# Values as the weight operand, gates over summed outputs, and VectorE making the remainders, in a hybrid attention layer

## What was changed

1. A dilated head's values become the weight operand, 128 columns (high and low halves), and the transposed probabilities move, high and low side by side (`pT`, 256 columns): one matmul for each key block in place of two. The product comes out transposed; ScalarE copies parts of it to the other half of the partitions, VectorE adds the parts in two steps, and multiplies by the gate. ScalarE scales the gate by the inverse denominators, and TensorE transposes it ahead of the second head's values.
2. VectorE makes the remainders (`w_lo`) of all units from `dv0` to four units past `dk5`, and GpSimd none of those.
3. The addition of the key mask to the bias tables (`mask_tables`, two of 128 x 704) moves from GpSimd to VectorE, to step 15 of the section, ahead of the section's evacuation.
4. The sums go to the split for the projection without the former transpose; that split moves to the first unit of the next dk section.

```diff
@@ -166,7 +166,7 @@
 
 GATES, DV_ENDS = [f"g{c}" for c in range(4)], [END[f"dv{s}"] for s in range(3)]
 BY_DVE = [name in ("q0", "mt") or i % 2 == 1 and name[0] == "w" or name in GATES and (i % 4 == 1 or u - 1 in DV_ENDS)
-          or u > END["dk5"] + AHEAD and u % 2 == 1 for u, (name, i) in enumerate(UNITS)]
+          or FIRST["dv0"] <= u <= END["dk5"] + AHEAD or u > END["dk5"] + AHEAD and u % 2 == 1 for u, (name, i) in enumerate(UNITS)]
 
 LO_COUNT = [sum(BY_DVE[v] == BY_DVE[u] for v in range(u + 1)) for u in range(NU)]
 
@@ -231,9 +231,9 @@
 
 LAST_PAIR = {FIRST["o2"] + 3 * s // 2: s for s in range(KT - 1)}
 
-GATE_AT = {END["g0"] - 1: 0, END["g1"] - 1: 1, **{UNITS.index((f"dk{g}", 0)): g + 1 for g in range(1, 6)}, FIRST["o2"]: 7, max(LAST_PAIR): 8}
-MIX_TURNS = {UNITS.index(("dv2", 5)): 0, UNITS.index(("dv2", 6)): 1, **{UNITS.index((f"dk{g}", 1)): g + 1 for g in range(1, 6)},
-             FIRST["o2"] + 1: 7, max(LAST_PAIR) + 2: 8}
+GATE_AT = {END["g0"] - 1: 0, END["g1"] - 1: 1, UNITS.index(("dk1", 0)): 2}
+MIX_TURNS = {UNITS.index(("dv2", 5)): 0, UNITS.index(("dv2", 6)): 1, UNITS.index(("dk1", 1)): 2}
+MIX_SPLITS = {**MIX_TURNS, **{UNITS.index((f"dk{g}", 0)): g + 1 for g in range(2, 6)}, FIRST["o2"]: 7, max(LAST_PAIR): 8}
 O_COPIES = {("o3", O3_FIRST + 1): "o0", ("o3", O3_FIRST + 2): "o1", ("o3", O3_FIRST + 3): "o2"}
 O_SQUARES = {("o3", O3_FIRST + 2): "o0", ("o3", O3_FIRST + 3): "o1", ("o3", O3_FIRST + 4): "o2"}
 
@@ -407,8 +407,7 @@
                 over_v = sb("over_v", [P, KB, N_DIL, 2 * DH], F32, ph1)
             vhl = sb("vhl", [P, KB, N_DIL, 2 * DH], F32R, ph)
             sc = sb("sc", [P, 2, KB * P], F32, ph)
-            pT_hi = sb("pT_hi", [P, KB, P], F32R, ph)
-            pT_lo = sb("pT_lo", [P, KB, P], F32R, ph)
+            pT = sb("pT", [P, KB, 2, P], F32R, ph)
             tab = sb("tab", [P, 2, KEYS], F32, ph)
             qT_hi = sb("qT_hi", [P, P], F32R, ph)
             qT_lo = sb("qT_lo", [P, P], F32R, ph)
@@ -426,6 +425,9 @@
         wpost = [over_h[:, c // 2, c % 2 * 8:c % 2 * 8 + 8, KEYS:TOK_A] for c in range(4)]
         at_a = mix[:, :].rearrange("p (b c) -> p b c", b=NBLK // 2)
 
+        pT_hi, pT_lo = pT[:, :, 0, :], pT[:, :, 1, :]
+        o_sum = [mix[:, X_GLA + 3 * P * n:X_GLA + 3 * P * n + P] for n in range(2)]
+        o_moved = [mix[:, X_GLA + 3 * P * n + P:X_GLA + 3 * P * (n + 1)] for n in range(2)]
         acc, xsq0, xsq = mix[:, 0:SEQ], mix[:, SEQ:D], [at_b[:, 2 * n:2 * n + 2, :].rearrange("p b c -> p (b c)") for n in range(X_TMP)]
         ms = [mrows[j % 2][:, :] for j in range(len(HALVES))]
         lrn, diag, invk = e1[0:2 * 32, :], e2, qnat[:, 0:KEYS]
@@ -471,7 +473,7 @@
         q_turned, q_hi, q_lo, logits, negmax_done, exps, p_turned, p_hi, p_lo, o_done, den_done, o_half, head_done = sems(
             "q_turned", "q_hi", "q_lo", "logits", "negmax_done", "exps", "p_turned", "p_hi", "p_lo", "o_done", "den_done", "o_half", "head_done")
         at_hi_done, at_lo_done, gate_w_in, hi_pool, gated = sems("at_hi_done", "at_lo_done", "gate_w_in", "hi_pool", "gated")
-        at_hi_early, at_lo_early, half_least = sems("at_hi_early", "at_lo_early", "half_least")
+        at_hi_early, at_lo_early, part_done = sems("at_hi_early", "at_lo_early", "part_done")
         tab_landed = sems("tab_landed0", "tab_landed1")
         tab_ready, twins_set, twin_exp, carried = sems("tab_ready", "twins_set", "twin_exp", "carried")
 
@@ -518,6 +520,10 @@
             slot = RAW_SLOT[u][0]
             n = 8 + slot - RAW
             return w_lo[:, slot, :] if slot < RAW else vhl[:, n // 2, n % 2 * 4:n % 2 * 4 + 4, :].rearrange("p h c -> p (h c)")
+
+        def turned(r):
+
+            return o_sum[(r - 3) % 2] if r > 2 else ps[:, ROUND_BANK[r], 0:ROUNDS[r][1] * P]
 
         def mixed(hi, b, n=1):
 
@@ -662,12 +668,6 @@
                         src = src.rearrange("a (p n) -> (a p) n", n=pitch - 1)[:, 0:n]
                         pool.dma_start(tab[:, hd, c:c + n], src).then_inc(tab_landed[hd], 16)
 
-            def mask_tables(g):
-
-                for hd in range(2):
-                    pool.wait_ge(tab_landed[hd], 32 * (g + 1))
-                    pool.tensor_tensor(tab[:, hd, :], tab[:, hd, :], pad[:, :], ALU.add).then_inc(tab_ready, 1)
-
             pool.memset(ident[:, :], 0.0).then_inc(ident_set, 1)
             pool.memset(rel_sb[:, :], 1.0).then_inc(rel_set, 1)
             pool.wait_ge(ident_set, 1)
@@ -685,9 +685,6 @@
                         pool.wait_ge(bias_spread, 16 * 4 * N_DIL)
                         load_tables(0)
                         pool.dma_start(pad[:, :], pad_row[0:1, :].to_broadcast([P, KEYS])).then_inc(pad_in, 16)
-                    if name == "dv2" and k == 14:
-                        pool.wait_ge(pad_in, 16)
-                        mask_tables(0)
                     for h, stage in GLA_AT.get((u, k), ()):
                         if stage == G_SUMS and h + 1 < N_GLA:
                             pool.wait_ge(g_z, h + 1)
@@ -696,8 +693,6 @@
                     if name in ATT_IN and ATT_IN[name][0] == "dil" and ATT_IN[name][1] < PAIR5:
                         if k == 6:
                             load_tables(ATT_IN[name][1] + 1)
-                        if k == 13:
-                            mask_tables(ATT_IN[name][1] + 1)
 
         @block.scalar
         def _(act):
@@ -936,6 +931,20 @@
                             m, b0, nb = turns(kind, n, t)
                             act.wait_ge(p_turned, m + 1)
                             act.activation(pT_hi[:, b0:b0 + nb, :], ps[:, TB, 0:nb * P].rearrange("p (b c) -> p b c", c=P), ACT.Copy).then_inc(p_hi, 1)
+                    if kind == "dil" and k == AT_TURN[kind][hd][1]:
+
+                        j, c = 2 + g // 4, (2 * g + hd) * DH
+                        act.wait_ge(den_done, n + 1)
+                        act.wait_ge(evac_act, SEC_NO[f"g{j}"] + 1)
+                        scaled = act.activation(mix[:, c:c + DH], sg[:, j % 2, g % 4 * P + hd * DH:g % 4 * P + (hd + 1) * DH], ACT.Copy, scale=arden[:, hd:hd + 1])
+                        if hd == 1:
+                            scaled.then_inc(gated, 1)
+                    if kind == "dil" and k == AT_VALUES[kind][hd]:
+
+                        act.wait_ge(o_done, n + 1)
+                        mine, other = slice(hd * DH, (hd + 1) * DH), slice((1 - hd) * DH, (2 - hd) * DH)
+                        w = (hd + 1) * P
+                        act.activation(o_moved[g % 2][mine, 0:w], ps[other, OB, 0:w], ACT.Copy).then_inc(o_half, 1)
                     if k == AT_EXPS[kind][hd]:
                         act.wait_ge(negmax_done, n + 1)
                         w = KEYS if kind == "dil" else MEM
@@ -959,7 +968,7 @@
 
                 b0, nb = ROUNDS[r]
                 act.wait_ge(m_turned, r + 1)
-                act.activation(mixed(True, b0, nb), ps[:, ROUND_BANK[r], 0:nb * P].rearrange("p (k c) -> p k c", c=P), ACT.Copy).then_inc(m_hi, 1)
+                act.activation(mixed(True, b0, nb), turned(r).rearrange("p (k c) -> p k c", c=P), ACT.Copy).then_inc(m_hi, 1)
 
             act.dma_start(cols[:, :], norm_cols).then_inc(cols_in, 16)
             act.dma_start(xta[:, 0, 0:P], x_t[0, :, 0:P]).then_inc(cols_in, 16)
@@ -1014,8 +1023,8 @@
                     hi(u + 1 + AHEAD)
                 if u + 1 == END[name] and name in SEC_NO and name[0] != "o" and name != "g3":
                     evac(name)
-                if u in MIX_TURNS:
-                    mix_hi(MIX_TURNS[u])
+                if u in MIX_SPLITS:
+                    mix_hi(MIX_SPLITS[u])
                 if u == NU - 1 - AHEAD:
 
                     act.preload_act_table_set("sqrt_and_others")
@@ -1208,11 +1217,8 @@
 
                 if r < 2:
                     j, (c, n), at, heads = r, GATE_COLS[r][0], 0, (g_mixed, 1)
-                elif r == 2:
+                else:
                     j, (c, n), at, heads = 3, GATE_COLS[3][1], 2 * P, (head_done, N_MEM)
-                else:
-                    p = r - 3
-                    j, c, n, at, heads = 2 + p // 4, p * P, P, p % 4 * P, (head_done, N_MEM + 2 * p + 2)
                 dve.wait_ge(evac_act, SEC_NO[f"g{j}"] + 1)
                 dve.wait_ge(*heads)
                 dve.tensor_tensor(mix[:, c:c + n], mix[:, c:c + n], sg[:, j % 2, at:at + n], ALU.mult).then_inc(gated, 1)
@@ -1223,7 +1229,7 @@
                 if r == 0:
                     dve.wait_ge(invk_set, 1)
                 dve.wait_ge(m_hi, r + 1)
-                dve.tensor_tensor(mixed(False, b0, nb), ps[:, ROUND_BANK[r], 0:nb * P].rearrange("p (k c) -> p k c", c=P),
+                dve.tensor_tensor(mixed(False, b0, nb), turned(r).rearrange("p (k c) -> p k c", c=P),
                                   r32(mixed(True, b0, nb)), ALU.subtract).then_inc(m_lo, 1)
 
             def keys_in(h):
@@ -1346,9 +1352,9 @@
                     carry(logits, 2 * a + half + 1)
                     for hd in range(2):
```

(67 more changed lines are left out.)

## The program it belongs to

```python
h = rmsnorm(x, norm_pre_w)                    # (1, 1024, 2048)
dq, dk, dv, gq, gk, gv, g_lr, mq, gate = split(h @ w_in)
# dilated attention: 12 heads of 64, three patterns (128,1),(512,4),(2048,16)
logits = q @ k.T + bias; masked; p = exp(logits - max); den = sum(p)
a = sum over patterns of softmax(lse) * (p @ v / den)
o_gla = chunked gated linear attention, 4 heads of 256, then rmsnorm
o_mem = attention of 4 heads of 64 into 256 memory tokens
mix = concat([a (768), o_gla (1024), o_mem (256)])
y = (mix * silu(gate)) @ w_out
out = x + rmsnorm(y, norm_post_w)
```

## The kernel as it stood

| | |
|---|---|
| time, median of 3 (lowest to highest) | 653.47 us (653.24 to 653.75) |
| profiled execution: time, span of the slowest core | 654.71 us, 652.9 us |
| PE busy | 630.0 us (96%) |
| DVE busy | 287.2 us (44%) |
| ACT busy | 360.3 us (55%) |
| POOL busy | 388.4 us (59%) |
| spans of the eight cores | 648.0 to 652.9 us |

### Profiler output for the unedited kernel

One profiled execution on the slowest core, in us unless ns is written; L12 is line 12 of the kernel. 1 busy time (PEld: TensorE's weight loads), 2 busy tenths in 40 slices (PEclk: granted clock), 3 DMA queues, 4 the chain that ended last, 5 costly groups with the idle time before them and its releaser, 6 DMA issues.

```text
span 652.9 us, 10584 instructions; the slowest of 8 cores (648.0 to 652.9 us)
## 1 busy us (share of the span) xinstructions
PE 630.0 (96%) x3866; PEld 557.6 (85%) x3866; DVE 287.2 (44%) x517; ACT 360.3 (55%) x691; POOL 388.4 (59%) x332
## 2 busy tenths in 40 slices
PE   7999999999989999999999999999989999999794
PEld 7888988888978888888899989899979989899573
DVE  3999545444792222222402322311334344343787
ACT  6888255764954455444544645546474444434574
POOL 2443427637656666555566566577696585685473
PEclk9999999999999999999999999999999999999898
DMA  8988533543464777777766767646757443456781
GB/s 243 283 252 242 147 106 93 167 127 109 120 169 129 201 196 201 201 197 184 204 177 168 210 174 203 199 133 171 197 155 188 128 125 111 140 144 209 198 268 64
DMA packets 65878, 113.18 MB, mean 173 GB/s; under 512 B 12087, under 2 KB 18423, under 8 KB 65828
## 3 DMA queue, kind: packets, MB, share of 16 engines
q1 hardware_dynamic: 63136, 106.95, 59.1%
q0 software_dynamic: 2000, 4.79, 2.8%
q10 hardware_dynamic: 692, 0.78, 0.4%
HBM read 111.39 MB, written 6.99 MB: 181 GB/s over the span
## 4 chain that ended last, share of the span: by engine, by line
PE 83%; DVE 7%; ACT 4%; issue 2%; POOL 2%; DMA 2%; SPq 0%; DVEq 0%; ACTq 0%; POOLq 0%
PE ps L1574 28%; PE ps L1496 5%; PE ps L1502 5%; PE ps L1499 5%; PE ps L1523 4%; PE ps L1472 4%; PE ps L1470 4%; PE ps L1471 4%; PE ps L1524 4%; PE ps L1525 4%; PE ps L1637 2%; PE ps L1706 1%; ACT w_hi L727 1%; PE ps L1715 1%; DVE at_lo L1322 1%
## 5 line engine op out<-in xcount | busy, mean ns | idle before, releaser
L650 POOL TENSOR_TENSOR w_lo<-w_raw,w_hi 128x512 fp32r<-128x512 f32 x236 | 310.4, 1336 | 193.4 <-ACT w_hi L727 191.6
L727 ACT ACTIVATE w_hi<-w_raw 128x512 fp32r<-128x512 f32 (+1 forms) x314 | 188.4, 622 | 144.5 <-PE ps L1574 40.9
L1574 PE MATMUL ps<-hTa_hi,w_hi 128*128 128x352 f32 (+1 forms) x352 | 92.6, 344 | 0.4 <-POOL w_lo L650 0.4
L1059 DVE TENSOR_TENSOR w_lo<-w_raw,w_hi 128x512 fp32r<-128x512 f32 x62 | 53.4, 866 | 80.7 <-ACT w_hi L727 80.1
L1574 PE MATMUL ps<-hTa_lo,w_hi 128*128 128x352 f32 (+1 forms) x352 | 87.4, 329 | 0.0
L1574 PE MATMUL ps<-hTa_hi,w_lo 128*128 128x352 f32 (+1 forms) x320 | 79.2, 329 | 0.0
L1523 PE MATMUL ps<-w_hi,hTa_hi 128*128 128x256 f32 x240 | 68.5, 285 | 0.8 <-POOL w_lo L650 0.5
L1524 PE MATMUL ps<-w_lo,hTa_hi 128*128 128x256 f32 x240 | 67.0, 279 | 0.0
L1525 PE MATMUL ps<-w_hi,hTa_lo 128*128 128x256 f32 x240 | 66.9, 279 | 0.0
L1574 PEld LDWEIGHTS ps<-hTa_hi,w_hi 128*128 128x128 f32 x352 | 57.5, 189 | 6.9 <-issue 3.5
L1574 PEld LDWEIGHTS ps<-hTa_lo,w_hi 128*128 128x128 f32 x352 | 57.9, 188 | 0.0
(11 more groups left out here) (263 smaller groups left out, 1265.1 us busy)
## 6 DMA issues: line engine op xcount, KB each, us to landing
w_raw<-in_w_units SPq DMA_DIRECT2D x274, 256.0 KB, 4.0
w_raw<-in_x_units SPq DMA_DIRECT2D x32, 256.0 KB, 3.8
xta<-in_x_t SPq DMA_DIRECT2D x15, 384.0 KB, 5.9
bias_tables<-bias_rows SPq DMA_DIRECT2D x24, 160.0 KB, 4.2
over_v<-in_w_units SPq DMA_DIRECT2D x14, 256.0 KB, 4.8
w_raw<-in_w_units SPq DMA_DIRECT2D x16, 192.0 KB, 6.0
tab<-bias_tables POOLq DMA_DIRECT2D x12, 256.0 KB, 4.1
xtb<-in_x_t SPq DMA_DIRECT2D x16, 128.0 KB, 6.8
```

The costliest lines, as they stand in the source:

```text
L650: pool.tensor_tensor(low(u), raw(u), r32(w_hi[:, u % PARTS, :]), ALU.subtract).then_inc(lo_pool, 1)
L727: act.activation(dst[:, 0:n], src[:, 0:n], ACT.Copy).then_inc(hi_done, 1)
L1574: mm = pe.matmul(out_, wt, (thi, tlo)[part], start=first and n == 0 and opens, stop=final and n == len(passes) - 1 and closes)
```

## On the chip

The edit cost 2.2% of the run time.

The changed kernel is slower by 2.15%: 668.8 us against 653.5 us in the medians, ratio of the runs 1.0215 (95% interval 1.0192 to 1.0238), which is 14 us. 659 us had been forecast. Some executions of every kernel here, one of the five of the changed kernel among them (721.3 us), run slower with half or all of the cores at a lower clock; the ratios leave them out and the rows of the traces come from cores at the usual clock, and so the ratio gives 14 us where the medians of the table are 15.3 us apart.

A forecast was written before the change was run, and what follows sets the result against it. The prediction took TensorE as the limit, so only its time and new waits count: 653.5 - 7.5 + 3.6 + 11 is about 661, taken as 659 us for overlap, 80% range 647 to 668.

The forecast's parts named there:

- The new value form saves 7.5 us of matmuls: At each key block of the values, one 256-column matmul replaces two: 0.22 to 0.12 us, 72 times, about 7.5 us less.
- After dv0 and dv1 TensorE waits 1.8 us each, after dv2 nothing is added: At ends of dv0 and dv1, TensorE waits for VectorE's remainder behind its evacuation, 3.6 us together; dv2's existing 1.6 us stays.
- After dk1 to dk4 it waits 2.7 us each, 11 us: At four dk section ends, masks and sum steps delay kTn, kT_lo and the remainder: about 2.7 us each, 11 us.
- Behind dk5 nothing is added: After dk5 the kernel already waits 3.4 us on kT_lo, so a similar wait there adds nothing.
- The sum is 661, and some of the queue overlaps, so 659: Whole kernel: 653.5 - 7.5 + 3.6 + 11, about 661 us, taken as 659 because some of the queue will overlap.

## Afterwards

### Why the prediction was wrong: the half clock behind the waits had no term

The main cause of the slowdown: VectorE works in order, and the remainder that TensorE needs next stood in its list behind the masks and the evacuation of the section just ended. TensorE idled eight times, 16.4 us, at the ends of dv0 to dv2 and dk1 to dk5, and behind more than half of the waits over 2 us it ran at half clock for a while; filling five of these waits with idle matmuls took 4.9 us (about 2.5 to 7.3) off the kernel. Giving nine remainders of the whole stretch back to GpSimd brought the ratio from 1.0215 to 1.0047; giving back remainders and masks made the kernel 0.74% faster than before.

1. *The new value form saves 7.5 us of matmuls.* In TensorE's time this is right. A stretch of a dk section in which TensorE waits for nothing took 25.04 us before and 23.78 us with the new form and both remainders and masks on GpSimd (core 2; start of the same transposition in one section and in the next, first two rows before, last two with the new form):

```profile
529.94 0.27 PE L1662 MATMUL ps<-ident,qnat 128*128 128x128 f32 x1
...
554.98 0.27 PE L1662 MATMUL ps<-ident,qnat 128*128 128x128 f32 x1
...
528.34 0.27 PE L1695 MATMUL ps<-ident,qnat 128*128 128x128 f32 x1
...
552.12 0.27 PE L1695 MATMUL ps<-ident,qnat 128*128 128x128 f32 x1
```

That is 1.26 us for two heads, so about 7.5 us for twelve. In the kernel's time it was too much: with remainders and masks both back on GpSimd the kernel was 4.8 us (2.9 to 6.7) faster. A new step with both inputs in SBUF, ahead of dk5's evacuation, took 3.3 us beside GpSimd's work and left a wait of 2.85 us, with half clock behind it, where most cores had under 1 us of waits. In the changed kernel GpSimd is silent at that step, and it takes 0.29 us.
2. *After dv0 and dv1 TensorE waits 1.8 us each, after dv2 nothing is added.* The first was right: 1.73 and 1.68 us, though the rows it named give 424.76 + 0.69 - 423.98 = 1.5 us; TensorE's first product there began at 423.76, which gives 1.7. After dv2 it was 2.24 us; the 1.6 us that the page before shows there are those of the slowest core, while core 0 of the same profile has 0.37 us in all. One core's wait had been taken for the kernel's.
3. *After dk1 to dk4 it waits 2.7 us each, 11 us.* The queue was seen rightly (masks, kTn, kT_lo, remainder) and the size was near: 2.07 to 2.35 us, 8.6 us together. Against the kernel with both back on GpSimd, the masks alone cost 6.7 us and the remainders alone 7.3 us (the remainders with their waits behind dv0 to dv2).
4. *Behind dk5 nothing is added.* 2.11 us after, against 3.4 us on the slowest core before but under 1 us on core 0: the same slip as in step 2.
5. *The sum is 661, and some of the queue overlaps, so 659.* This is the step that failed. The waits as a sum were nearly right, 14.6 us forecast and 14.8 us measured, by errors in both directions that cancel, which is luck. But the sum had waits only, and no term for what TensorE's clock does behind them, about 4 to 5 us; and it was shaded down by 2 us where it should have gone up. Masks and remainders together cost 18.9 us (1.0215 - 0.9926), while the two alone add to 14.0. The 4.9 us more (about 1.5 to 8 by the intervals) are not waits. From 340 us on these sum to 19.7 us a core with both on VectorE, 12.4 with the masks alone, 13.0 with the remainders alone and 5.9 with neither (here cores 0 to 3): over the 5.9 that is 13.8 against 6.5 + 7.1. What does not add up is the half clock: 3.4 stretches a core with both, 0.8 and 0.5 with one of the two, 1.0 with neither. With one of the two undone the waits behind dk1 to dk4 are 0.5 or 1.4 us and no half clock follows them, with both they are 2.1 us and it does. These are 500 to 600 us of core 2 in the changed kernel, with the remainders back, and with the masks back; the granted clock, third from the right, is 0.97, 1.00 and 1.00:

```profile
500.00:600.00 100.00, 91.36 (x547) 83.05 (x546) 58.61 (x143) 42.83 (x98) 7.98 (x15) 0.97 0.49 136
...
500.00:600.00 100.00, 93.94 (x582) 85.13 (x581) 47.48 (x112) 46.44 (x107) 56.24 (x53) 1.00 0.51 147
...
500.00:600.00 100.00, 96.24 (x596) 87.28 (x596) 59.81 (x144) 47.83 (x109) 20.50 (x24) 1.00 0.53 147
```

Filling the five waits behind dk1 to dk5 with idle matmuls took 4.9 us off the changed kernel, at the same work on VectorE; some 0.9 us of it is chance, half-clock stretches that were missing behind dv2, where no filler stood.

The account, in means over the eight cores: from 340 us on the waits add up to 19.73 us in the changed kernel and to 4.96 us in the kernel before, 14.8 more. The matmuls take 7.5 us off. Of the 48 waits of 2.06 to 2.35 us that the eight cores of the changed kernel have, 27 come with a stretch at half clock, 3.4 a core; the kernel before has four such stretches, all behind dk5, 0.5 a core. The 2.9 more, at 1.4 us each (below), are 4.1 us. 14.8 - 7.5 + 4.1 is 11.4 us, and the spans grew by 12.6 us in the mean (650.4 to 663.0); 1.2 us remain unassigned. The 14 us of the ratio are those of the slowest core.

The clock is seen in the chain of work that ended last, changed kernel, slowest core (start us, duration, what): the same first 6 and next 12 matmuls of a dk section, behind dk1, where the clock stayed full, and behind dk2, where it did not.

```profile
512.80 1.21 PE ps L1609 x6
514.12 1.93 PE ps L1609 x12
...
539.08 1.59 PE ps L1609 x6
540.89 2.98 PE ps L1609 x12
```

3.14 us against 4.57 us, 1.43 us for one such stretch. The windows show the granted clock of both places (core 5; last three columns: clock, DMA share, GB/s), first behind dk1, then behind dk2:

```profile
511.00:513.50 2.50, 0.70 (x4) 0.73 (x5) 2.41 (x5) 2.50 (x6) 0.00 (x0) 1.00 0.87 284
```

and behind dk2

```profile
537.50:540.00 2.50, 0.92 (x5) 0.95 (x6) 2.50 (x5) 2.31 (x5) 0.00 (x0) 0.94 0.67 220
540.00:542.50 2.50, 2.50 (x11) 2.43 (x10) 1.55 (x4) 0.47 (x2) 0.00 (x0) 0.50 0.00 0
```

0.50 is the lower of the two levels, 1.2 GHz. On this core it came behind dv2, dk2, dk3 and dk4; 4 x 1.43 = 5.7 us on the slowest core. The Trainium skill, "TensorE: Matmul & The Clock Gate", Part 1, lists these two levels, 1.2 and 2.4 GHz, in its table of states and says that recent activity of the engine sets them. The windows agree on the levels (0.50 and 1.00; the 0.94 stands where a stretch holds both).

What keeping GpSimd out saved is also in the rows: in the kernel before, kT_lo of 352 columns took 1.3 and 1.6 us beside GpSimd's remainders, and 0.52 us in the changed kernel. The Trainium skill, "SBUF — State Buffer", section "Who interferes with whom", says that a VectorE instruction with two SBUF inputs contends with a GpSimd instruction that reads SBUF, and not one with at most one SBUF input outside the modes that use two ports. The traces agree: 3.31 us for a step of 0.29 us with two SBUF inputs, and 0.29 us for the step of the same size before it with one input in PSUM.

### What to carry to other kernels

Where an engine works in order, ask of each piece of work moved to it what stands ahead of it at the tightest spot, and how long its consumer can wait; nine pieces at section ends cost about what all 118 cost (11.0 and 12.2 us). Moving two things to the same queue can cost more than the two costs added, since the wait they make together can be long enough that TensorE's clock halves behind it. Behind the waits of 2.06 to 2.35 us of this kernel that came in 27 cases of 48, at 1.4 us each, so a forecast has to carry it as a term with a chance. Take the waits of the kernel before from several cores; the slowest one had two that the others did not.

### What the runs showed of the hardware

The half clock came with waits of TensorE that were 2.06 to 2.35 us long, 27 times in 48 in the changed kernel, at the same place and with the same length on one core and not on another: behind dk1, with 2.1 us, core 5 kept its clock and core 0 did not. Behind single waits of 1.3 to 1.7 us at these section ends it was not seen on any core of any of the kernels. But in the kernel before, cores 0, 3 and 7 fell to 0.50 at 608 to 610 us behind waits of only 0.27, 0.69 and 1.07 us that lay within 4 us, and four other cores with the same waits did not. Five waits filled with eight matmuls of ones each, 1.95 us of them, left the clock full on all eight cores; behind dv2 of the same run it stayed full on all eight too, with an unfilled wait of 2.24 us. What decides the case was not tried.

A 0.29 us step of VectorE with two SBUF inputs took 3.3 us beside three instructions of GpSimd in a row. The kernel before shows the same on its slowest core alone: one kT_lo of 352 columns took 4.46 us there, 1.3 us on the seven others, and that was its wait of 3.4 us behind dk5.
